# Gate and up projections as seven Strassen products for each two feature tiles

**Trace summary.** The page is one execution under the profiler, slowest core; times in us unless marked ns, Lnnn a source line. Parts: engine busy times, 40 slices in busy tenths (PEclk is TensorE's granted clock), DMA queues, the critical chain, the costliest instruction groups (busy, mean ns, idle before and its releaser), DMA issues.

```text
span 1809.9 us, 33627 instructions
## 1 busy us (share of the span) xinstructions
PE 1767.3 (98%) x14360; PEld 1695.1 (94%) x14360; DVE 940.7 (52%) x2072; ACT 593.4 (33%) x1042; POOL 21.3 (1%) x22
## 2 busy tenths in 40 slices
PE   7999999999999999999999999999999999999996
PEld 7899889998899999999999988899879999999996
DVE  5675776544454334434566666845445443443344
ACT  4312444424342212212332224543334322222232
POOL 0100000000000000000001000000000000000000
PEclk9999999999999999999999999999999999999998
DMA  5312124324123222223332122242322232222222
GB/s 195 100 60 74 65 96 140 94 71 134 59 82 94 94 82 86 90 84 92 107 101 68 59 86 84 95 134 82 100 94 84 80 94 93 83 82 94 86 97 77
DMA packets 52347, 166.27 MB, mean 92 GB/s; under 512 B 6889, under 2 KB 9961, under 8 KB 51945
## 3 DMA queue, kind: packets, MB, share of 16 engines
q1 hardware_dynamic: 52200, 164.14, 28.5%
HBM read 152.92 MB, written 11.15 MB: 91 GB/s over the span
## 4 chain that ended last, share of the span: by engine, by line
PE 89%; DVE 6%; ACT 2%; issue 2%; SPq 0%; DMA 0%; DVEq 0%; ACTq 0%
PE proj L784 25%; PE proj L786 25%; PE proj L787 25%; PE work L978 2%; PE work L994 2%; PE work L965 1%; PE work L825 1%; DVE w_lo L1243 1%; PE proj L774 1%; PE proj L775 1%; PE proj L776 1%; DVE s_a L1567 1%; PE work L942 1%; PE work L986 1%; PE work L561 1%
## 5 line engine op out<-in xcount | busy, mean ns | idle before, releaser
L786 PE MATMUL proj<-xg_lo,w_hi 128*128 128x272 f32 x1664 | 447.2, 288 | 0.0
L787 PE MATMUL proj<-xg_hi,w_hi 128*128 128x272 f32 x1664 | 446.3, 286 | 0.0
L1243 DVE TENSOR_TENSOR w_lo<-raw,w_hi 128x1024 fp32r<-128x1024 f32 (+1 forms) x269 | 324.6, 1208 | 115.2 <-ACT w_hi L1038 114.3
L786 PE MATMUL proj<-xn_lo,w_hi 128*128 128x272 f32 x1376 | 372.6, 289 | 0.0
L787 PE MATMUL proj<-xn_hi,w_hi 128*128 128x272 f32 x1376 | 372.0, 289 | 0.0
L784 PE MATMUL proj<-xg_hi,w_lo 128*128 128x272 f32 x1664 | 344.8, 288 | 0.0
L1038 ACT ACTIVATE w_hi<-raw 128x1024 fp32r<-128x1024 f32 (+1 forms) x269 | 277.2, 1036 | 171.6 <-PE proj L787 168.6
L786 PEld LDWEIGHTS proj<-xg_lo,w_hi 128*128 128x128 f32 x1664 | 312.7, 188 | 0.0
L787 PEld LDWEIGHTS proj<-xg_hi,w_hi 128*128 128x128 f32 x1664 | 312.3, 188 | 0.0
L784 PE MATMUL proj<-xn_hi,w_lo 128*128 128x272 f32 x1376 | 295.2, 296 | 14.4 <-DVE w_lo L1219 9.6
L786 PEld LDWEIGHTS proj<-xn_lo,w_hi 128*128 128x128 f32 x1376 | 260.9, 190 | 0.0
(11 more groups left out here) (287 smaller groups left out, 1851.6 us busy)
## 6 DMA issues: line engine op xcount, KB each, us to landing
raw<-in_weights SPq DMA_DIRECT2D x270, 512.0 KB, 3.6
out_k_fm<-kh SPq DMA_DIRECT2D x8, 272.0 KB, 2.8
out_y_fm<-y SPq DMA_DIRECT2D x8, 272.0 KB, 2.4
out_p_att_v<-vtok_a SPq DMA_DIRECT2D x8, 256.0 KB, 2.0
out_mk_fm<-mkT SPq DMA_DIRECT2D x8, 256.0 KB, 3.9
xkT<-in_mem_kT SPq DMA_DIRECT2D x8, 256.0 KB, 3.2
xv<-in_mem_v SPq DMA_DIRECT2D x8, 256.0 KB, 3.9
out_p_mem_v<-mv SPq DMA_DIRECT2D x2, 1024.0 KB, 5.4
```

What stands on the lines that cost most here:

```text
L786: mm(pb[h][:, 0:HALF], wh, xl[:, a:b], start=False, stop=False)
L787: last = mm(pb[h][:, 0:HALF], wh, xh[:, a:b], start=False, stop=final)
L1243: v.tensor_tensor(w_lo[:, s, 0:nt, :], raw[:, r, 0:nt, :], w_hi[:, s, 0:nt, :].bitcast(F32), ALU.subtract).then_inc(split_lo, 1)
```

**Old kernel.**

- median time of the runs: 1813.44 us
- span of the profiled execution: 1809.9 us
- PE busy: 1767.3 us (98%), 14360 matmuls
- DVE (VectorE) busy: 940.7 us (52%), 2072 instructions
- ACT (ScalarE) busy: 593.4 us (33%), 1042 instructions
- POOL (GpSimd) busy: 21.3 us (1%), 22 instructions
- chain that ended last: PE 89%, DVE 6%, ACT 2%, issue 2%
- `w_hi<-raw` on ACT, x269: 277.2 us, 1036 ns each
- weights by DMA: 270 x 512 KB, 3.6 us to landing

**Reference program.**

```python
def trunk_layer(x, layer, lp, rel_bias, mem_k, mem_v, past_k, past_v, ml_state, conv_prev):
    ...
    x = x + mixed @ w_out
    ...
    x = x + oc @ w_co

    xn = rmsnorm(x, g_ffn)
    x = x + (jax.nn.silu(xn @ w_gate) * (xn @ w_up)) @ w_down
```

**Modification.** Two gate (or two up) tiles make one pair. The weight is cut in 2x2 blocks (two feature tiles, two halves of the 8 input tiles), the activation in 2x2 (the same halves of the inputs, two halves of the tokens), and seven products of 4 weight blocks each replace eight; each product has the same three high and low matmuls per block. GpSimd makes four sums of weights per pair (`sums`), which are split like weights (parts 1 and 2; part 0 and 3 are raw blocks). The sums of activations are made once for each layer in the steps of `co`. VectorE adds the products into `ev`; GpSimd multiplies the activated gate by `rstd`. There are four `raw` buffers in place of three; the seven weight slots are each held once. The memory plan is laid out anew, and the attention bias is loaded in each layer. The fence has, in this order: constants, the list of steps, the weight slots, TensorE, ScalarE, VectorE, GpSimd.

```diff
-RAW, LA = 3, 1
-NHL = LA + 2
+RAW, LA, RING = 4, 1, 3
+
+
+PRODUCTS = ("p1", "p5", "p2", "p6", "p4", "p3", "p7")
+P_SLOT = {"p1": 0, "p2": 1, "p5": 2, "p6": 3, "p7": 4, "p3": 5, "p4": 6}
+P_BANK = {"p2": 0, "p6": 1, "p5": 2, "p7": 3, "p3": 4, "p1": 5, "p4": 6}
+P_PART = {"p1": 0, "p2": 0, "p5": 1, "p6": 1, "p7": 2, "p3": 2, "p4": 3}
+PART_OF = [("p1", "p2"), ("p5", "p6"), ("p7", "p3"), ("p4",)]
+KH = KT // 2
...
+    start = len(pairs)
+    steps.extend([("sum", (start, 0)), ("sum", (start, 1)), ("sum", (start + 1, 0))])
+    residual("co", 2, True)
     for f in range(N_FF):
-        for m in range(f * HID, min(FT, (f + 1) * HID)):
-            if m:
-                steps.extend(tile("gate", m))
-            steps.extend(tile("up", m))
-        residual(DOWN[f])
+        ms = range(f * HID, min(FT, (f + 1) * HID), 2)
+        for m in ms:
+            for kind in ("gate", "up"):
+                q = pair(kind, m)
+                end = m == ms[-1] and kind == "up"
+                head = q == start
+                steps.extend([("prod", (q, 0)), ("part", (q, 2))])
+                if m == ms[0] and kind == "gate":
+                    steps.append(("part", (q, 3)))
+                steps.extend([("prod", (q, 1)), ("prod", (q, 2))])
+                if head:
+                    steps.extend([("norm_sum", 2), ("norm", 2)])
+                steps.extend([] if end else [("part", (q + 1, 0))])
+                steps.extend([("prod", (q, 3)), ("post", (q, 0)), ("first", q) if end else ("part", (q + 1, 1)), ("prod", (q, 4))])
+                steps.extend([] if end else [("part", (q + 1, 3))])
+                if kind == "up":
+                    steps.append(("gated", q - 1))
+                if not end:
+                    steps.append(("sum", (q + 1, 1)))
+                if not end and (m != ms[-1]):
+                    steps.append(("sum", (q + 2, 0)))
+                steps.extend([("prod", (q, 5)), ("prod", (q, 6)), ("post", (q, 1))])
+        if f < N_FF - 1:
+            steps.extend([("sum", (len(pairs), 0)), ("sum", (len(pairs), 1)), ("sum", (len(pairs) + 1, 0))])
+        residual(DOWN[f], 0, f < N_FF - 1)
...
+        def product_weights(p):
+
+            s = P_SLOT[p]
+            return (a22_hi, a22_lo) if s == 6 else (w_hi[:, KH * s:KH * s + KH, :], w_lo[:, KH * s:KH * s + KH, :])
+
+        def halves(x):
+
+            return x.rearrange("p (h t) -> p h t", h=2)
+
+        def part_operands(q, part):
+
+            u = pairs[q][3]
+            if part == 0:
+                return raw[:, u % RAW], w_hi[:, 0:KT, :], w_lo[:, 0:KT, :]
+            if part == 3:
+                return raw[:, (u + 1) % RAW, KH:KT, :], a22_hi[:], a22_lo[:]
+            s = sums[:, 2 * part - 2:2 * part].rearrange("p n k c -> p (n k) c")
+            return s, w_hi[:, KT * part:KT * part + KT, :], w_lo[:, KT * part:KT * part + KT, :]
+
+        def tile_of_pair(m):
+
+            return ev[:, 3:5, :] if m else ev[:, 0:6:5, :]
...
+                    def product(q, p):
+
+                        head = q == 0 or pairs[q - 1][0] != l
+                        split_in(pe, ("part", (q, P_PART[p])))
+                        if p == "p1":
+                            if q:
+                                pe.wait_ge(copied, q)
+                        elif q:
+                            pe.wait_ge(combined, 4 * q - 4 + {"p2": 1, "p6": 1, "p5": 2, "p7": 3, "p3": 3, "p4": 4}[p])
+                        if p in ("p2", "p6", "p5", "p7"):
+                            s = 0 if p in ("p2", "p6") else 1
+                            if PLAN.freed_at_pair[q][s]:
+                                pe.wait_ge(slot_free[s], PLAN.freed_at_pair[q][s])
+                        if head and p in ("p1", "p3", "p4"):
+                            b = P_BANK[p] - 4
+                            pe.wait_ge(free[b], PLAN.filled_before[l, "prod", (q, PRODUCTS.index(p))][b])
+                        wh, wl = product_weights(p)
+                        o = psum[:, P_BANK[p], 0:HALF]
+                        for k in range(KH):
+                            if p in ("p1", "p2", "p3"):
+                                i = ("p1", "p2", "p3").index(p)
+                                xh, xl = b_hi[:, i, k, :], b_lo[:, i, k, :]
+                                if head:
+                                    pe.wait_ge(S.b_lo_s, (0 if p == "p1" else KH) + k + 1)
+                            elif p == "p5":
+                                xh, xl = b_hi[:, 3, k, :], b_lo[:, 3, k, :]
+                                if head:
+                                    pe.wait_ge(S.xg_lo_s, KT + k + 1)
+                            else:
+                                i = ("p7", "p6", "p4").index(p)
+                                xh, xl = t_hi[:, k, i, :], t_lo[:, k, i, :]
+                                if head:
+                                    pe.wait_ge(S.xg_lo_s, KT + KH + k + 1)
+                            mm(o, wl[:, k, :], xh, start=k == 0, stop=False)
+                            mm(o, wh[:, k, :], xl, start=False, stop=False)
+                            last = mm(o, wh[:, k, :], xh, start=False, stop=k == KH - 1)
+                        last.then_inc(unit_done, 1)
...
+                    def split_part(q, part):
+                        src, hi, _ = part_operands(q, part)
+                        u = pairs[q][3] + (part == 3)
+                        if part in (0, 3):
+                            act.wait_ge(raw_in[u % RAW], 16 * (u // RAW + 1))
+                        else:
+                            act.wait_ge(summed, 4 * q + 2 * part)
+                        if PLAN.slot_wait["part", (q, part)]:
+                            act.wait_ge(unit_done, PLAN.slot_wait["part", (q, part)])
+                        af(hi, src, ACT.Copy).then_inc(split_hi, 1)
...
+                        elif kind == "prod" and PRODUCTS[j[1]] == "p1":
+                            q = j[0]
+                            product_full(act, q, "p1")
+                            if q:
+                                act.wait_ge(combined, 4 * q - 1)
+                            af(ev[:, 1, :], psum[:, P_BANK["p1"], 0:HALF], ACT.Copy).then_inc(copied, 1)
+                        elif kind == "post" and j[1] == 1:
+                            _, name, m, _ = pairs[j[0]]
+                            for i in range(2):
+                                if name == "gate":
+                                    act.wait_ge(S.g_in, m + i + 1)
+                                    af(gated[:, i, :], gated[:, i, :], ACT.Silu).then_inc(S.g_act_s, 1)
+                                else:
+                                    act.wait_ge(S.hid_in, m + i + 1)
+                                    af(halves(hid_hi[:, (m + i) % HID, :]), tile_of_pair(i), ACT.Copy).then_inc(S.hid_hi_s, 1)
...
+                            if name == "co":
+                                i, x = k % KH, xT[:, k, :]
+                                if k < KH:
+                                    af(xs[:, i, :], x, ACT.Copy, scale=g[:, k:k + 1])
+                                    af(b_hi[:, 0, i, :], x[:, 0:HALF], ACT.Copy, scale=g[:, k:k + 1]).then_inc(S.xg_hi_s, 1)
+                                else:
+                                    af(b_raw[:, 1:3, i, :], halves(x), ACT.Copy, scale=g[:, k:k + 1])
+                                    af(b_hi[:, 1:3, i, :], halves(x), ACT.Copy, scale=g[:, k:k + 1]).then_inc(S.xg_hi_s, 1)
...
+                    def split_part(q, part):
+                        src, hi, lo = part_operands(q, part)
+                        dve.wait_ge(split_hi, PLAN.split_no["part", (q, part)] + 1)
+                        v.tensor_tensor(lo, src, hi.bitcast(F32), ALU.subtract).then_inc(split_lo, 1)
+
+                    def post(q, stage):
+
+                        def both(x):
+                            return x.broadcast_to([P, 2, HALF])
+
+                        base = 4 * q
+                        if stage == 0:
+                            if q and pairs[q - 1][0] == l:
+                                was, m_was = pairs[q - 1][1:3]
+                                dve.wait_ge(S.g_in if was == "gate" else S.hid_lo_s, m_was + 2)
+                            dve.wait_ge(copied, q + 1)
+                            product_full(dve, q, "p6")
+                            v.tensor_tensor(ev[:, 0:3:2, :], psum[:, 0:2, 0:HALF], both(ev[:, 1:2, :]), ALU.add).then_inc(combined, 1)
+                            return
+                        product_full(dve, q, "p7")
+                        dve.wait_ge(combined, base + 1)
+                        v.tensor_tensor(ev[:, 1:3, :], psum[:, 2:4, 0:HALF], both(ev[:, 2:3, :]), ALU.add).then_inc(combined, 1)
+                        dve.wait_ge(combined, base + 2)
+                        v.tensor_tensor(ev[:, 4:6, :], psum[:, 3:5, 0:HALF], both(ev[:, 1:2, :]), ALU.add).then_inc(combined, 1)
```

(120 more changed lines are left out.)

357 lines of the change are left out of this document (213 added, 144 removed).

**After the run.** The edit cost 0.93% of the run time.

The kernel after takes 1829.72 us (median of 4 runs, 1827.95 to 1830.89) against 1812.38 us for the kernel before on the same chip (4 runs, 1811.15 to 1813.79). The ratio is 1.0093, 95% interval 1.0079 to 1.0107: slower by 0.9%. The span of the profiled execution is 1829.1 us, 19.2 us above the 1809.9 us of before.

What follows compares the result with a forecast made beforehand. TensorE bounds the kernel before; after, VectorE's 11.2 us cycle plus GpSimd contention makes about 12.1 us per pair against 11.96. That costs 6 us, changes of stage 6 more, giving 1825 us, range 1783 to 1860.

Steps and rivals of the forecast that it cites:

- TensorE's saving: Gate and up pairs: 84 matmuls instead of 96, 10.47 us against 11.96; 528 fewer over 44 pairs, 65.8 us off TensorE.
- VectorE's own cycle: Per gate or up pair, VectorE's splits, additions, combining and handoffs come to about 11.2 us, over TensorE's 10.47.
- Contention: In each pair, GpSimd and VectorE take turns at two-operand SBUF work, adding 0.8 to 1 us, to about 12.1 us.
- All 44 pairs at that pace: Gate and up pairs of two layers at about 12.1 us against 11.96 before: 6 us slower in all.
- Changes of stage: First pair after the co tiles, sums before p2, down waiting for the last hidden tiles: 1 us each, 6 in all.
- The strongest counter-case: GpSimd's operations fall into VectorE's gaps; pairs near 11.2 us save 33 us, less 5 at stage changes: 1785 us.

**Why the prediction was right, and where its terms were off.**

The prediction was 1825 us, slower than before; the kernel took 1829.72 us. The main cause of the outcome: GpSimd's weight sums read SBUF beside VectorE's operations with two SBUF operands, each engine lengthens the other's work, and VectorE's chain then sets the pace of a pair in TensorE's place. With GpSimd's operations cut to one column from the second pair of each layer on (which leaves out most of each sum), the same kernel takes 1778.5 us: 51 us less, and 34 us under the 1812.4 us of before. With GpSimd writing a constant in the place of the sums, for 29.6 of 40 us (28.3 in the kernel after) and reading nothing, it takes 1777.0 us.

- TensorE's saving. The prediction took 528 matmuls at 124.6 ns, 65.8 us. The count is right. A pair took 12.0 us before, and takes 10.59 us where TensorE is the limit (predicted 10.47), so the saving at hand was 62 us.
- VectorE's own cycle. The prediction added up its operations and handoffs to 11.2 us per pair, above TensorE's pace even without GpSimd. This step failed: with GpSimd's reading gone every pair but the first of a layer takes 10.59 us, and in a steady pair VectorE still waits 0.8 us for the last product. Its cycle is about 9.8 us, and the whole of the loss in a pair is contention.
- Contention, predicted to add 0.8 to 1 us and so to take a pair to 12.1 us. In the steady pairs (12.71 and 11.97 us in turn) GpSimd's reads lengthen VectorE's operations by 2.6 us: the split of a sum from 1.22 to 1.64 us, the split of the raw block from 0.68 to 1.78, the product of 544 columns from 0.72 to 1.07. The sum is right by luck: 9.8 and 2.6 us came instead of 11.2 and 0.9.
- All 44 pairs at that pace, +6 us. Off: the first two pairs of the second and the third group of a layer run at 10.59 us; their sums and first parts stand in the list of steps during the down tiles. All pairs but the first of each layer together came out 7.5 us shorter than before.
- Changes of stage, predicted as 6 us in all. This is the term that was mis-sized: 22 us, and 4.6 more came elsewhere. The first pairs of the two layers take 20.7 and 23.6 us where the same work took 13.1, 18.1 us more in all; down takes 4.0 more. VectorE has a backlog there: the last operand for p2 is ready at 516.4 us, 8.4 us after the last co matmul, and p4's PSUM bank is held by the norm until 524. Behind gaps of 3 us the granted clock reads 0.50, where it was 1.00 before; this makes the first pair of layer 1 longer than that of layer 0. GpSimd's sums lengthen two of VectorE's operations in the backlog from 0.44 to 1.06 and 1.41 us, but with GpSimd at one column, and both at 0.44 us again, the first pairs still take 20.6 and 20.7 us. Putting p4 last and holding GpSimd's sum back took 5.8 us off the kernel; in that run the clock reads 1.00 through the first pair of layer 0, and what is the clock's share was not taken apart. Moving VectorE's steps on finished co tiles forward took nothing off (1830.6 us), but it also put the addition of the last co tile back by 5.6 us. So the parts of this loss are seen in the trace, and their sizes are not shown one by one.

The two errors have opposite signs: +6 and +6 were said, -7.5 and +26.7 came, and 1825 lies near 1829.7 partly by that luck. The direction rests on a mechanism that the experiments bear out. The strongest counter-case, pairs near 11.2 us and 1785 us, is about what the kernel does once GpSimd's work is smaller and better placed: with the product with rstd folded into down, the next pair's sums split ahead of the activations, p4 last in the first pair, GpSimd's sum there held back and one sum moved to VectorE, it takes 1783.95 us.

**What to carry to other kernels.**

When arithmetic leaves the bounding engine for helpers, price the helpers together: GpSimd work that reads SBUF has to be added to VectorE's two-operand SBUF work, and the sum compared with the new, shorter period. Here that is 5.3 us of GpSimd and about 6.5 us of VectorE, 11.8 us against a period of 10.5 (an estimate from the operations' own lengths in the traces). It is not covered by GpSimd's own low share of the span (21%). Then ask which handoff closes the loop from one step to the next, and take work out of it (a factor per token can wait for the next linear result; the split that the next products need goes ahead of activations that nobody waits for yet): together these two edits gave 36 us, alone 8 and 11. The first step of a stage, where a backlog and new operands meet, deserves its own sum; here it cost 9 us in each layer.

**What the runs showed of the hardware that was not expected.**

GpSimd's memset of 1024 columns takes 954 ns and leaves VectorE's two-operand operations at their own length (684 ns for 512 columns), while a GpSimd sum of 512 columns takes 1.3 to 2.3 us beside them and lengthens a VectorE operation of 512 columns from 0.68 to as much as 1.77 us. Even a GpSimd operation of one column waits: in the run with one column, the first such sum took 942 ns on average, the one right behind it 187 ns:

```profile
L1967 POOL TENSOR_TENSOR sums<-raw 128x1 f32<-128x1 f32 x42 | 39.6, 942 | 190.0 <-DVE w_lo L1510 190.0
L1969 POOL TENSOR_TENSOR sums<-raw,sums 128x1 f32<-128x1 f32 x42 | 7.9, 187 | 0.0
```

The first is released together with VectorE's next split of 1.2 us, so it is held up for most of that operation, whatever its own size. In the first pair of a layer the clock fell to its lower level (1.2 GHz): over 517 to 519 us the granted clock reads 0.50 behind a gap of TensorE of 3.3 us, and matmuls then stood 0.23 us apart, as the chain of the kernel after shows, against 0.13 us later. The gap's length alone does not tell: in layer 0, behind a gap of 2.8 us, the clock fell as well with GpSimd at one column (0.50 over 517 to 519 us), and with p4 last and GpSimd's sum held back it stayed at 1.00. The chain:

```profile
520.83 0.23 PE psum L1006
...
524.72 0.13 PE psum L1004
```
